# Which half of the partitions takes which ranks: dealing the picked experts out by the half that holds the head

### What does this kernel compute?

```python
s = jnp.einsum('nhpd,hpkd->nhpk', q, sub_keys)          # two halves p, 128 keys each
sv, si = lax.top_k(s, 16)
cand = (sv[:, :, 0, :, None] + sv[:, :, 1, None, :]).reshape(n_tok, 8, 256)
top, pos = lax.top_k(cand, 16)                          # sorted, best first
idx = jnp.take_along_axis(cidx, pos, axis=-1)
gate = jax.nn.softmax(top, axis=-1)
a = jnp.einsum('td,thkd->thk', h, expert_down[idx])
act = jax.nn.gelu(a, approximate=False) * gate
out = jnp.einsum('thk,thkd->td', act, expert_up[idx])
```

### What does the change do?

Lower partitions take the even ranks of the heads held low and the odd ranks of the heads held high, upper partitions the rest. Until now lower partitions took the even ranks of all heads. `expert_f` and `pick_weight` are both filled through `halves`.

```diff
                         for half in range(2):
                             heads = slice(4 * b + 2 * half, 4 * b + 2 * half + 2)
                             held = slice(half * T, (half + 1) * T)
                             for taker in range(2):
-                                ins = own(of[taker * T:(taker + 1) * T, heads, :], held, slice(taker, TOPK, 2))
+                                ins = own(of[taker * T:(taker + 1) * T, heads, :], held, slice(taker ^ half, TOPK, 2))
                         return ins
```

### Where does the old version spend its time?

How to read it: one execution, slowest core, us unless ns; L and a number is a source line. 1 busy time by engine, 2 the same in 40 slices (tenths; PEclk the granted TensorE clock), 3 DMA queues, 4 the chain that set the end, 5 groups by cost and what they waited for, 6 DMA issues and landing times.

```text
span 847.7 us, 5768 instructions; the slowest of 8 cores (835.7 to 847.7 us)
## 1 busy us (share of the span) xinstructions
PE 629.5 (74%) x2328; PEld 209.8 (25%) x2328; DVE 230.7 (27%) x409; ACT 62.1 (7%) x155; POOL 126.9 (15%) x132
## 2 busy tenths in 40 slices
PE   2768669999998676777778787788867665776466
PEld 0222133344432221121222221232212221222121
DVE  1000010103000000000010000117839757879764
ACT  0110010001200000010000000101001100111000
POOL 0000000000000000000000000001316556567521
PEclk9897897888887899988777777878766667989768
DMA  9999999999999999999999999999999999989974
GB/s 269 322 331 335 337 336 336 332 341 334 341 337 343 341 339 338 343 339 341 334 343 332 343 343 338 336 338 342 336 331 325 327 334 312 321 291 293 338 259 135
DMA packets 33450, 275.18 MB, mean 325 GB/s; under 512 B 11907, under 2 KB 12163, under 8 KB 12427
## 3 DMA queue, kind: packets, MB, share of 16 engines
q1 hardware_dynamic: 14992, 207.63, 72.8%
q0 software_dynamic: 18432, 67.19, 24.0%
HBM read 341.32 MB, written 0.52 MB: 403 GB/s over the span
## 4 chain that ended last, share of the span: by engine, by line
DMA 70%; PE 21%; issue 4%; DVE 3%; POOL 2%; SPq 0%; ACT 0%; POOLq 0%; DVEq 0%
DMA slot_pair<-stream 51%; DMA slot_pair<-up,up_rows 12%; PE bank L391 11%; PE bank L652 5%; DMA home_last<-down,expert 4%; PE bank L466 4%; DMA slot_pair<-down,expert 3%; POOL slot_pair L360 1%; POOL slot_pair L374 1%; DVE products_b L1048 0%; PE h_rows L501 0%; SPq L323 0%; POOL home_mod L360 0%; PE h_rows L488 0%; POOL home_xr L360 0%
## 5 line engine op out<-in xcount | busy, mean ns | idle before, releaser
L391 PE MATMUL bank<-slot_pair,cond_rep 128*64 128x512 f32 x768 | 225.9, 742 | 96.2 <-DMA slot_pair<-stream 96.1
L652 PE MATMUL bank<-slot_pair,diag 128*64 128x512 f32 x480 | 133.6, 719 | 68.2 <-DMA slot_pair<-up,up_rows 61.0
L391 PE MATMUL bank<-slot_pair,h_t 128*64 128x512 f32 x448 | 125.1, 718 | 18.0 <-DMA slot_pair<-stream 16.8
L391 PEld LDWEIGHTS bank<-slot_pair,cond_rep 128*64 128x64 f32 x768 | 62.7, 165 | 251.8 <-issue 137.4
L360 POOL DMA_INDIRECT home_xr<-down,expert x6 | 6.1, 1012 | 590.6 <-DVE expert L1022 586.3
L652 PEld LDWEIGHTS bank<-slot_pair,diag 128*64 128x64 f32 x480 | 43.9, 165 | 157.5 <-issue 153.0
L374 POOL DMA_INDIRECT slot_pair<-up,up_rows x64 | 63.3, 989 | 88.3 <-PE bank L652 44.4
L391 PEld LDWEIGHTS bank<-slot_pair,h_t 128*64 128x64 f32 x448 | 36.3, 159 | 101.0 <-issue 79.7
L831 DVE TENSOR_TENSOR small<-h_rows,vec 128x8 f32<-128x8 f32 x8 | 1.0, 166 | 175.2 <-PE h_rows L410 175.2
L391 PE MATMUL bank<-slot_pair,m_t 128*64 128x512 f32 x128 | 36.8, 728 | 10.5 <-DMA slot_pair<-stream 9.8
L466 PE MATMUL bank<-slot_pair,h_t 128*128 128x512 f32 x64 | 33.9, 701 | 1.5 <-DMA slot_pair<-stream 1.5
(11 more groups left out here) (179 smaller groups left out, 354.7 us busy)
## 6 DMA issues: line engine op xcount, KB each, us to landing
slot_pair<-stream SPq DMA_DIRECT2D x97, 2048.0 KB, 32.9
xr<-x_rows SPq DMA_DIRECT2D x1, 1024.0 KB, 14.8
pool_wt<-pool_w SPq DMA_DIRECT2D x1, 1024.0 KB, 35.4
keys<-keys_t SPq DMA_DIRECT2D x1, 1024.0 KB, 35.7
slot_pair<-up,up_rows POOLq DMA_INDIRECT x64
vec<-vec_in SPq DMA_DIRECT2D x1, 488.5 KB, 5.6
slot_pair<-down,expert POOLq DMA_INDIRECT x22
out<-x SPq DMA_DIRECT2D x1, 256.0 KB, 2.1
```

The costliest lines, as they stand in the source:

```text
L391: mm = pe.matmul(bank[b][h * T:(h + 1) * T, :], lhs(cc), w[:, c, h, :], start=(cc == 0 and not opened), stop=(cc == 2 * count - 1))
L652: mm = pe.matmul(bank[g][h * T:(h + 1) * T, :], lhs, rows[:, h * BANK:(h + 1) * BANK], start=first, stop=last)
```

### How long did it take before?

| what | value |
|---|---|
| median of 3 runs | 839.63 us (839.38 to 839.72) |
| the profiled execution's own time (slowest core's span) | 847.7 us |
| spans of the 8 cores in it | 835.7 to 847.7 us |
| busy: PE, DVE, POOL, ACT | 629.5, 230.7, 126.9, 62.1 us |
| DMA: packets, bytes | 33,450, 275.18 MB |
| chain that ended last: DMA, PE | 70%, 21% of the span |

### What happened to the run time?

About level: a run takes 0.24% less time than it did.

The kernel took 837.96 us after the change (median of 22 runs) against 840.18 us before (22 runs beside them). The ratio is 0.9976, with a 95% interval of 0.9964 to 0.9987: a small gain, 2.0 us by the ratio, 1.1 to 3.0 us by its interval.

What follows compares the result with a forecast made beforehand. The prediction took the DMA engines to bound the last third. Lower engines' excess of 8 to 12 us, bounded by about 11 us of idle, less a buffer wait that stays, gave 6 to 7 us: 833 us, 826.5 to 838.5.

Steps and rivals of the forecast that it cites:

- What bounds the gathers: Last third of the kernel: bound by the DMA engines, with a mean DMA share of 0.99 from 680 us.
- That the engines belong to halves: Gathers: engines 0 to 7 serve partitions 0 to 63, so lower partitions have engines of their own; no row showed it.
- That the lower half carried 4 to 6% too much: Gathered rows: heads keeping an odd number of ranks give the lower half one row more, 4 to 6% above the mean.
- What the excess costs: Gathers: lower engines work 8 to 12 us beyond the mean and end last; evening the halves saves 6 to 7 us.
- the prediction's bound: Mean engine idle at 740 to 770 and 800 to 848 us, before the last gather: about 11 us as most gain.
- The feared way to a slower kernel: Near the end: bursts fill the rings, a late group adds one more 7.62 us wait, 844 us; slower had 0.07.

### Why the prediction had the direction right and the size wrong

The forecast was 833 us, 6 to 7 us faster than before; the gain measured was 2.0 us (1.1 to 3.0). The main cause is that most of the time in which the DMA engines stood idle was not the lopsided halves' doing: with even halves 8.9 of 11.0 us of it stayed.

**What bounds the gathers: right.** They end by the DMA engines: in the stretch where only gathers run these are busy for 188 to 190 of 197 to 201 us, before and after. Halving VectorE's dot product took 68 us of its work away and brought no time, and 2.9% more bytes on core 7 went with 3.4 us more.

**That the engines belong to halves: right.** With ranks 0 to 7 of every head on the lower partitions the kernel took 872.88 us, and with the same rows in the same gathers spread evenly over the halves 854.47 us; the mean idle time of the engines was 39.3 and 12.0 us. The Trainium skill ("DMA: Bandwidth & Descriptors", The descriptor swizzle) gives partitions 0 to 63 to engines 0 to 7; these two times agree for the halves, and which eight partitions of a half go together no run here shows.

**That the lower half carried 4 to 6% too much: slightly high.** Counted from the reference's picks it was 3.6%, 6.8 us on top of the mean engine's 189.6 us, and it is gone after the change. The prediction let nearly half of the heads keep an odd number of ranks; it is 37% of them, as 1,200 of 4,096 keep all 16.

**What the excess costs: this step failed.** The prediction counted 8 to 12 us of engine time at the mean price of a row, and then took more than half of the 11 us that the engines stood idle for the lopsided halves' doing. Of the idle only 2.1 us went, from 11.0 to 8.9 us as a mean of the cores. (That the prediction's bound, about 11 us from two stretches of core 6, equals this mean is chance: core 6 alone had 14.9 us in the stretch of gathers.) Nor was the excess paid at the mean price of a row: a lagging half cost a third to a half of it. The large lopsidedness, ranks 0 to 7 all on the lower half, shows that: an excess of 63 us lengthened the gathers by 19.3 us. About 32 us of it or more were made good because the loaded engines ran faster while the others rested: 185.9 us busy, times 1.34, would be 249 us, and they had 217.2, which is 344 ns a row or less in place of 385. The rest, up to 12.0 us, disappeared in time in which the engines wait with even halves too. The small excess was paid at a like rate, 2.0 of 6.8 us in the runs and 3.4 in the traces.

The Trainium skill ("DMA: Bandwidth & Descriptors", Where 436 GB/s comes from) says that for transfers from HBM the limit is the HBM side, about 358 GB/s for a core, below what the engines' ports would carry. The traces agree: with all 16 engines at work core 6 moved 338 to 344 GB/s between 560 and 620 us, 21.1 to 21.5 GB/s for each, while a row in 312 ns, the mean with ranks 0 to 7 on the lower half while 6 to 9 engines were at work, is 26 GB/s, which from 16 engines would be 420. So with all at work the engines get less than one can carry; that it is the HBM that limits them, no run here shows. Where the supply is shared, an engine's excess rows are not worth their mean time.

**What stays open.** At the small excess the two discounts were not told apart. In the kernel before only some 2% of the rows ran while 11 or fewer engines were at work, and a row was not faster with 11 to 15 at work (388 to 394 ns) than with all (386 ns). So there the waits that stay with even halves, 8.9 us, are the likelier place for the missing 3 to 5 us. At one price for all rows the lower engines were busy for 189.6 and 6.8 of 200.6 us before, so they were idle for some 4.2 us, an estimate, and after the change for the 8.9 us of all engines: what they no longer carry became in part a wait. That is worked out from means; which wait it is, no run shows. It is not VectorE's: with its dot products halved, 9.0 us were left. The ring of eight slots for `up` rows, which GpSimd waits for TensorE to clear (44.4 us on core 6 before, 43.2 us after), was not changed in any run; of the idle time of the engines only 1.1 of 8.9 us fell in that wait, and 4.2 us while GpSimd was issuing gathers. Whether GpSimd's own time for a gather, 0.99 us, is the limit there, or such idle time is the aftermath of a wait just ahead of it, was not tried. Nor is what the change brings settled in the kernels whose tokens were put in an order that evens out the groups of partitions (0.23%) and whose dot products were halved (0.08%): their intervals overlap.

**The feared way to a slower kernel did not come.** A burst that fills the rings and makes one more wait near the end would have given 844 us. On core 6 the last wait for `up` rows is 8.32 us after and was 7.62 us before, one of the same kind and not one more.

### What carries over to other kernels?

Before pricing a lopsided queue, ask whether each engine is at its own limit or all share one supply: here an excess of 34% cost a third of its rows' mean time, and one of 3.6% a third in the runs and half in the traces. Do not give the mean idle time of the engines to the lopsidedness without a reason: here 8.9 of 11.0 us of it stayed when the halves were even. And compare two profiled executions from the first instruction that the change can touch: here 9.8 of 12.2 us lay ahead of it.

### What was not expected of the hardware?

An 8 KB row from HBM took 309 ns in the median in every kernel, and 386 ns in the mean of the kernel before: 29% of the rows took over 330 ns, and the slowest twentieth over 750. With ranks 0 to 7 all on the lower half, where the upper engines rest for part of the time, only 16% took over 330 ns; with the same rows spread evenly, on the same chip, 33%.

One group of eight partitions (two runs of four in one half) with up to 16% more rows than the mean cost nothing that could be measured: with the tokens in an order that evens these groups out the kernel had a ratio of 0.9991 (0.9963 to 1.002) to the kernel before. If such a group has an engine to itself, which no run here shows, one busy engine among sixteen has room.
